# Expert weights in four slots of 4 MB instead of eight of 2 MB, with 32 KB runs, a column step of four, six extra matmuls at the router, and the final norm's weight spread by TensorE

**Profiler page.** The page is one execution under the profiler, slowest core; times in us unless marked ns, Lnnn a source line. Parts: engine busy times, 40 slices in busy tenths (PEclk is TensorE's granted clock), DMA queues, the critical chain, the costliest instruction groups (busy, mean ns, idle before and its releaser), DMA issues.

```text
span 1618.2 us, 22720 instructions
## 1 busy us (share of the span) xinstructions
PE 1249.6 (77%) x9409; PEld 848.5 (52%) x9409; DVE 579.3 (36%) x992; ACT 383.8 (24%) x549; POOL 15.3 (1%) x49
## 2 busy tenths in 40 slices
PE   7999999999999999875755755855756665755854
PEld 6888888888888888742422422422422422422522
DVE  6766776767767654400200200201101102002012
ACT  6444344443434435310100100100100100100101
POOL 0000000000001000000000000000000000000000
PEclk9999999999999999987978987978987978888888
DMA  7655555555556586999999999999999999999996
GB/s 276 187 174 166 157 175 163 167 172 156 165 174 190 181 309 238 361 400 422 428 425 426 427 425 428 426 424 428 426 426 427 425 427 428 423 428 427 423 427 252
DMA packets 151222, 526.31 MB, mean 325 GB/s; under 512 B 11232, under 2 KB 77056, under 8 KB 117888
## 3 DMA queue, kind: packets, MB, share of 16 engines
q1 hardware_dynamic: 145968, 522.97, 81.9%
q10 hardware_dynamic: 5200, 2.57, 0.5%
HBM read 523.42 MB, written 2.10 MB: 325 GB/s over the span
## 4 chain that ended last, share of the span: by engine, by line
PE 54%; DMA 42%; DVE 2%; issue 1%; SPq 1%; ACT 0%; DVEq 0%; ACTq 0%
DMA wslot<-in_w 42%; PE pair L1011 12%; PE pair L1013 12%; PE pair L1012 12%; PE pair L1325 7%; PE four L1269 2%; PE pair L1347 2%; PE four L1360 1%; PE four L1109 1%; DMA wslot<-in_w_in 1%; SPq L575 0%; PE four L1079 0%; PE four L1113 0%; PE four L1097 0%; DVE resid L1889 0%
## 5 line engine op out<-in xcount | busy, mean ns | idle before, releaser
L1325 PE MATMUL pair<-wslot,gates 128*32 128x256 f32 x4096 | 319.6, 481 | 246.3 <-DMA wslot<-in_w 246.3
L1325 PEld LDWEIGHTS pair<-wslot,gates 128*32 128x32 f32 x4096 | 174.2, 137 | 396.1 <-issue 354.7
L1464 DVE TENSOR_TENSOR w_lo<-wslot,w_hi 128x2048 fp32r<-128x2048 f32 x107 | 244.1, 2288 | 48.4 <-ACT w_hi L701 47.6
L701 ACT ACTIVATE w_hi<-wslot 128x2048 fp32r<-128x2048 f32 x107 | 204.8, 1914 | 148.1 <-DMA wslot<-in_w_in 62.0
L1011 PE MATMUL pair<-w_hi,act_hi 128*128 128x512 f32 x576 | 229.1, 398 | 0.0
L1806 DVE SCALAR_TENSOR_TENSOR qa<-qa,pair 128x128 f32<-128x128 f32 x32 | 9.2, 288 | 611.8 <-ACT qa L920 611.8
L1013 PE MATMUL pair<-w_hi,act_lo 128*128 128x512 f32 x576 | 224.7, 390 | 0.0
L1012 PE MATMUL pair<-w_lo,act_hi 128*128 128x512 f32 x576 | 224.1, 389 | 0.0
L1347 PE MATMUL pair<-wslot,qa 128*32 128x512 f32 x992 | 119.6, 611 | 30.7 <-ACT qa L922 18.0
L920 ACT ACTIVATE qa<-pair 128x128 f32<-128x128 f32 x32 | 8.9, 278 | 516.5 <-PE pair L1325 516.5
L1011 PEld LDWEIGHTS pair<-w_hi,act_hi 128*128 128x128 f32 x576 | 108.2, 188 | 23.3 <-issue 2.7
(11 more groups left out here) (263 smaller groups left out, 1043.7 us busy)
## 6 DMA issues: line engine op xcount, KB each, us to landing
wslot<-in_w SPq DMA_DIRECT2D x191, 2048.0 KB, 32.2
wslot<-in_w_in SPq DMA_DIRECT2D x43, 1024.0 KB, 5.1
wslot<-in_w_in SPq DMA_DIRECT2D x128, 256.0 KB, 3.6
wslot<-in_w_out SPq DMA_DIRECT2D x16, 1024.0 KB, 5.0
wslot<-in_w_br_attn SPq DMA_DIRECT2D x8, 1024.0 KB, 5.0
wslot<-in_w_br_hgrn SPq DMA_DIRECT2D x8, 1024.0 KB, 5.0
resid<-in_x SPq DMA_DIRECT2D x4, 512.0 KB, 9.0
resid<-in_x SPq DMA_DIRECT2D x2, 1024.0 KB, 8.3
```

Source lines behind the costliest of these rows:

```text
L701: nc.scalar.activation(w_hi[u % UNITS][:, :, :], w_raw[:, u % UNITS], ACT.Copy).then_inc(hi_ready, 1)
L1325: last = nc.tensor.matmul(hp[c * SL:(c + 1) * SL, 0:2 * P], xg[:, kk, q * SL:(q + 1) * SL], wslot[:, at:other + 1:other - at, k * CH + c * ...
L1464: nc.vector.tensor_tensor(w_lo[u % UNITS][:, :, :], w_raw[:, u % UNITS], w_hi[u % UNITS][:, :, :].bitcast(F32), ALU.subtract)\
```

**Starting point.**

| | before |
|---|---|
| time, median of 3 | 1621.62 us |
| the profiled execution: its time, its span | 1620.0 us, 1618.2 us |
| PE busy, share of the span | 1249.6 us, 77% |
| DVE busy; ACT busy | 579.3 us; 383.8 us |
| HBM read; mean over the span | 523.42 MB; 325 GB/s |
| chain that ended last, by engine | PE 54%, DMA 42%, DVE 2%, issue 1% |
| idle time of PE before L1325, all of it released by weight loads | 246.3 us |
| 64 matmuls of L1325 (half an expert's gate and up) in the chain: the first, the last of all | 3.59 us, 5.38 us |
| expert weight loads: count, size, median time from issue to landing | 191 of 2048 KB, 32.2 us |

**Computes.**

```python
h = h + merged @ w_out[l]
hn = rmsnorm(h, moe_norm_g[l])
h = h + hierarchical_moe(hn, ...)      # top-1 of 4 groups, then top-2 of its 8 experts, per token
return rmsnorm(h, final_norm_g)
# one expert e, for the tokens routed to it:
hb = jax.nn.silu(xb @ w1[e]) * (xb @ w3[e])    # w1, w3: 2048 x 512
y = hb @ w2[e]                                 # w2: 512 x 2048
```

**Change tried.** The eight slots of 2 MB become four of 4 MB in the same memory. An expert is now three loads (gate, up, down), each a whole matrix in runs of 32 KB on a partition. To have such runs in w2 too, partition p takes the rows 4p to 4p+3 of w2, and PE reads the columns of w1 and w3 with a step of four, so that the hidden units come out in that order. The loads of the first two experts and of the last one stay in pieces of a half or less. PE marks three parts of an expert as used where it marked four quarters. Gate and up stand in the lower or the upper half of the PSUM row according to their slots.

At the router, PE runs six matmuls of 256 columns on constants between its logits and the rank sums, into PSUM that nobody reads. The final norm's weight, which a DMA broadcast over 128 partitions (1 MB) after the router's logits, now comes as four rows of 2 KB early, and PE spreads it with four matmuls in the last group, which ACT copies out of PSUM.

```diff
@@ -63,12 +63,15 @@
 SLOTS = 8
-LOADS = 6
-RING = (4, 6, 0, 1, 2, 3, 5, 7)
+BIGS = SLOTS // 2
+LOADS = 3
+BIG_RING = (2, 3, 0, 1)
+PARTS = 3
 CAP = SL
 GX = P // SL
 GROUPS = NE // GX
 LIST = 16
+WARM = 6
 BIG = 1000.0
...
@@ -214,6 +217,7 @@
         fold = cst[:, K_LEV + T:K_LEV + T + NL]
+        fin_g = cst[0:NC, K_LEV + T + NL:K_LEV + T + NL + CH]
...
@@ -476,10 +483,19 @@
         w2_k = w2[0].rearrange("e (k p) n -> e p k n", p=P)
-        def slot_of(n):
-            return RING[n % SLOTS]
+        w2_p = w2[0].rearrange("e (p k) n -> e p k n", p=P)
+        big = wslot[:, :, :].rearrange("p (s h) n -> p s (h n)", h=2)
+        def big_of(n):
+            return BIG_RING[n % BIGS]
+        def gate_at(q):
+            return 0 if big_of(q * LOADS) < big_of(q * LOADS + 1) else P
+        def big_w2(b):
+            return big[:, b, :].rearrange("p (k n) -> p k n", k=4)
...
@@ -564,19 +580,16 @@
-            def load_expert(e, s, at, ahead=0):
-                if s < 4:
-                    src = (w1_p, w3_p)[s % 2][ahead:NE][bass.ds(e, 1), :, (s // 2) * KS:(s // 2 + 1) * KS, :]
-                    dst = slot(at)
-                else:
-                    src = w2_k[ahead:NE][bass.ds(e, 1), :, 2 * (s % 2):2 * (s % 2) + 2, :]
-                    dst = slot_w2(at)
-                sp.dma_start(dst, src.rearrange("a p k n -> (a p) k n")).then_inc(loaded[at], 16)
-            def first_load(at):
-                n = RING.index(at)
-                load_expert(n // LOADS, n % LOADS, at)
+            def load_rows(e, part, b, k, n, there, ahead=0):
+                rows = (w1_p, w3_p, w2_p)[part]
+                dst = big[:, b, :].rearrange("p (k n) -> p k n", k=(KD, KD, 4)[part])[:, k:k + n, :]
+                sp.dma_start(dst, rows[ahead:NE][bass.ds(e, 1), :, k:k + n, :].rearrange("a p k n -> (a p) k n")).then_inc(there, 16)
+            def load_half(n, h):
+                e, part = divmod(n, LOADS)
+                half = (KS, KS, 2)[part]
+                load_rows(e, part, big_of(n), h * half, half, rest_in[n] if h else loaded[big_of(n)])
...
@@ -589,30 +602,51 @@
                     sp.wait_ge(ohT_done, HEADS + ONE)
-                    first_load(4)
+                    load_half(0, 0)
                 if n == 3 * CU - 3:
-                    first_load(6)
+                    load_half(1, 0)
             for u in range(UNITS):
                 sp.wait_ge(unit_used, N_ALL - UNITS + 1 + u)
-                first_load(u)
-            for at in (5, 7):
-                first_load(at)
-            def load_next(e, j):
-                sp.wait_ge(quarter_used, e * 4 + (4 * (j // LOADS) + (1, 1, 2, 2, 3, 4)[j % LOADS]))
-                n = j + SLOTS
-                load_expert(e, n % LOADS, slot_of(n), ahead=n // LOADS)
+                load_half(2 + u // 2, u % 2)
+            for n in (0, 1):
+                load_half(n, 1)
+            for h in range(2):
+                sp.wait_ge(part_used, h + 1)
+                for n in (4, 5):
+                    load_half(n, h)
+            def load_next(e, m):
+                done, part = divmod(m + 2, LOADS)
+                sp.wait_ge(part_used, e * PARTS + (done * PARTS + (2, 2, 3)[part]))
+                b = big_of(6 + m)
+                load_rows(e, m % LOADS, b, 0, (KD, KD, 4)[m % LOADS], loaded[b], ahead=2 + m // LOADS)
             with sp.Fori(0, NE - 2 * GX + 1, GX) as e:
-                for j in range(GX * LOADS):
-                    load_next(e, j)
-            for j in range(GX * LOADS - SLOTS - 1):
-                load_next(NE - GX, j)
-            sp.wait_ge(quarter_used, (NE - GX) * 4 + 4 * 2 + 2)
-            at = slot_of(GX * LOADS - 1)
-            for k, there in ((2, loaded[at]), (3, last_in)):
-                sp.dma_start(slot_w2(at)[:, k % 2, :], w2_k[NE - 1][:, k, :]).then_inc(there, 16)
+                for m in range(GX * LOADS):
+                    load_next(e, m)
+            for m in range(LOADS):
+                load_next(NE - GX, m)
+            gate, up, down = (big_of(GX * LOADS - LOADS + n) for n in range(LOADS))
+            sp.wait_ge(part_used, (NE - 2) * PARTS)
+            load_rows(NE - 1, 0, gate, 0, KS, loaded[gate])
+            sp.wait_ge(part_used, (NE - 2) * PARTS + 2)
+            load_rows(NE - 1, 1, up, 0, KS, loaded[up])
+            load_rows(NE - 1, 0, gate, KS, KS, rest_in[0])
+            load_rows(NE - 1, 1, up, KS, KS, rest_in[1])
+            load_rows(NE - 1, 2, down, 0, 2, loaded[down])
+            for k, there in ((2, rest_in[2]), (3, last_in)):
+                load_rows(NE - 1, 2, down, k, 1, there)
+            def load_expert(e, s):
+                if s < 4:
+                    src = (w1_p, w3_p)[s % 2][bass.ds(e, 1), :, (s // 2) * KS:(s // 2 + 1) * KS, :]
+                    dst = slot(s)
+                else:
+                    src = w2_k[bass.ds(e, 1), :, 2 * (s % 2):2 * (s % 2) + 2, :]
+                    dst = slot_w2(s)
+                sp.dma_start(dst, src.rearrange("a p k n -> (a p) k n")).then_inc(rest_in[s], 16)
...
@@ -853,6 +887,7 @@
             act.dma_start(wr[:, :, NG:NR], w_router_expert[0].rearrange("(k p) n -> p k n", p=P)).then_inc(r_in, 16)
+            act.dma_start(fin_g, final_norm_g.rearrange("(c n) -> c n", c=NC)).then_inc(g3_in, 16)
             act.dma_start(br[:, 0:NG], b_router_group[0:1, :].to_broadcast([P, NG])).then_inc(r_in, 16)
...
@@ -897,8 +932,6 @@
                 hn_copy(NC - 1, slice(b, b + 1))
-            act.wait_ge(hg_ready, NC + 1)
-            act.dma_start(norm_g[:, :], final_norm_g.rearrange("(a d) -> a d", a=1).to_broadcast([P, D])).then_inc(g3_in, 16)
...
@@ -915,14 +948,18 @@
                     yp = pair[1][:, q % 2, :]
-                    act.wait_ge(quarter_used, g * (4 * GX) + (4 * q + 2))
+                    act.wait_ge(part_used, g * (PARTS * GX) + (PARTS * q + 2))
                     act.wait_ge(ghid_ready, g * GX + q + ONE)
-                    nc.scalar.activation(geh, hp[:, 0:P], ACT.Tanh, scale=0.5).then_inc(ge_exp, 1)
+                    if closing and q == 1:
+                        for c in range(NC):
+                            act.wait_ge(g3_spread, c + 1)
+                            nc.scalar.activation(norm_g[:, c * CH:(c + 1) * CH], four[:, c, :], ACT.Copy).then_inc(g3_ready, 1)
+                    nc.scalar.activation(geh, hp[:, gate_at(q):gate_at(q) + P], ACT.Tanh, scale=0.5).then_inc(ge_exp, 1)
                     act.wait_ge(ghT_ready, g * GX + (q + 1) + ONE)
                     nc.scalar.activation(ghT, hp[:, 2 * P:3 * P], ACT.Copy, scale=0.5).then_inc(ghT_copied, 1)
                     if closing and q == GX - 1:
                         break
-                    act.wait_ge(quarter_used, g * (4 * GX) + (4 * q + 4))
+                    act.wait_ge(part_used, g * (PARTS * GX) + (PARTS * q + 3))
                     for c in (0, 1):
...
@@ -1247,6 +1284,8 @@
+            for _ in range(WARM):
+                nc.tensor.matmul(pair[0][:, 1, 0:T], ident, cst[:, K_ATT:K_ATT + T], start=True, stop=True)
             pe.wait_ge(mask_ready, 1)
...
@@ -1257,7 +1296,7 @@
-                pe.wait_ge(loaded[slot_of(n)], g * (16 * GX * LOADS // SLOTS) + 16 * (n // SLOTS + 1))
+                pe.wait_ge(loaded[big_of(n)], g * (16 * GX * LOADS // BIGS) + 16 * (n // BIGS + 1))
             def group(g, closing=False):
...
@@ -1308,15 +1347,26 @@
                     if closing and q == 1:
+                        pe.wait_ge(g3_in, 16)
+                        for c in range(NC):
+                            nc.tensor.matmul(four[:, c, :], bc(ident[0:NC, c:c + 1], [NC, P]), fin_g, start=True, stop=True)\
+                                .then_inc(g3_spread, 1)
+                    if closing and q == 2:
+                        pe.wait_ge(g3_ready, NC)
                         for c in range(NC):
                             take_rows(0, c)
                     if closing and q == GX - 1:
                         before_last()
                     pe.wait_ge(ghT_copied, g * GX + q + ONE)
                     for half in range(2):
-                        for m in range(2):
-                            wait_load(g, LOADS * q + 2 * half + m)
-                        at, other = slot_of(LOADS * q + 2 * half), slot_of(LOADS * q + 2 * half + 1)
+                        for n in (LOADS * q, LOADS * q + 1):
+                            if half == 0:
+                                wait_load(g, n)
+                            elif q < 2:
+                                pe.wait_ge(rest_in[n], 16)
+                            elif closing and q == GX - 1:
+                                pe.wait_ge(rest_in[n % LOADS], 32)
+                        at, other = sorted((big_of(LOADS * q), big_of(LOADS * q + 1)))
                         for k in range(KS):
...
@@ -1324,9 +1374,9 @@
                                     hp[c * SL:(c + 1) * SL, 0:2 * P], xg[:, kk, q * SL:(q + 1) * SL],
```

(46 more changed lines are left out.)

**Outcome.** Run time went up by 3.9%.

The change made the kernel slower: 1684.9 us median of four runs (1683.15 to 1685.3), beside 1621.57 us for the kernel before on the same chip. The ratio is 1.0389, 95% interval 1.0376 to 1.0402. That is 63 us more, where 12 us less was forecast.

A forecast was written before the change was run, and what follows sets the result against it. The prediction took the kernel as bound by weight loads from about 690 us to the last expert. From 1621.6 us it subtracted 10.4 us for longer runs and 1 us for an earlier refill: 1610 us, range 1604 to 1619.

The forecast's parts named there:

- bound by its weight loads: From about 690 us to the last expert: DMA engines busy at a share of 1.01, moving 427 GB/s.
- Longer runs: Weight loads of experts 2 to 30: 9 ns saved per run, 0.36 us per expert, 10.4 us in all.
- The six matmuls keep the clock up for the first gather: At the router: first gather 3.8 instead of 5.4 us, refill 1.6 us earlier, counted as 1 us.
- The ring should stay fed: After gate and up land: 19.6 us of loads queued, PE needs 2 x 3.6 us, about 13 in a group's first expert.
- If PE reads a step of four at half speed: Strongest slower case, with run length giving nothing: 1630 us; chance 0.06 for all slower outcomes.
- the two ends: Half-speed PE reads cost 3.6 us before the first refill and 5.4 us after the last gate and up load.

**Why the prediction was wrong.**

The forecast was 1610 us (1604 to 1619), with 0.84 on faster. The kernel took 1684.9 us.

**The main cause.** Taking every fourth float32 column of w1 and w3 doubled PE's time for an expert's gate and up, 64 matmuls in 7.4 us instead of 3.6 us, and the ring of four 4 MB slots had too little slack to carry that over the start of each group of four experts. With adjacent columns and everything else as changed, the kernel took 1609.03 us (its hidden units no longer meet their rows of w2, so its output is another one, from the same amount of work): the step costs 75.9 us in the new ring. The same step in the old ring of eight 2 MB slots gave 1623.94 us, beside 1621.29 us for the kernel before at the same time. By medians:

| | adjacent columns | every fourth column |
|---|---|---|
| eight slots of 2 MB | 1621.3 us | 1623.9 us |
| four slots of 4 MB | 1609.0 us | 1684.9 us |

Neither of the two made the kernel slower by more than 2.7 us without the other. (The upper right kernel also has 16 KB runs in w2 for 8 KB, which at an estimated 9 ns a run is worth 16 x 9 ns x 32 = 4.6 us; the step itself costs some 7 us there. The lower row also has the six extra matmuls and the other spread of the norm's weight; neither of its kernels differs from the other in these.)

**How 3.8 us per half become 76 us.** At a group's start PE scatters the last group's results and gathers the rows of the new one. When it comes to the first expert's gate and up, both have already landed, and at most two loads of 4 MB are left in the queue. The next load needs a slot that this expert still holds in full. In the kernel after, PE started these matmuls at 1050.6 us and was through at 1069.4 us, 18.8 us later (7.4 + 3.8 + 0.2 + 7.4). What was left in the queue lasted only until 1063.0 us, 12.4 us from PE's start; behind that the share of the DMA engines was 0.01. With adjacent columns the same work took 11.3 us, and the share was 1.01 over it. In the old ring with the step of four, the first 64 of these matmuls already give back two slots, 7.4 us after their start, and the share was 1.00 to 1.01 as well.

Against the kernel with adjacent columns, the time from one group's gather to the next rose from 116.7 us (583.3 us over five groups) to 124.2 us (620.8 us over five), 7.5 us each. That is close to the 6.8 us for which the engines were idle in one group. The 76 us between the two kernels are 14.2 us up to the second group's gather (798.8 beside 784.6 us), 37.5 us in the five groups behind it, 7.9 us up to the last group's gather, and 16.4 us from there to the end. At the end no wait for a load is left in the chain of the kernel after from 1615.2 us on: it goes through the gate and up of the last two experts in full, 14.7 and 14.8 us. With adjacent columns the last load in the chain lands at 1588.9 us, and only 8 matmuls of w2 are left to do then.

**Step by step.**
- The kernel is bound by its weight loads from about 690 us: right before the change, and the reason why PE's idle time looked free.
- Longer runs (stretches that lie in one piece in HBM) save 9 ns a run, 10.4 us in all: right. With adjacent columns the changed kernel came to 1609.03 us, 12.3 us under the kernel before, for 10.4 us by the runs and 1.1 us by the earlier start; with w2 back in 8 KB runs it took 1617.07 us, 8.0 us more. The number of loads does not seem to count: an expert took 29.4 us both in three loads (w2 in 8 KB runs) and in six (gate, up and w2 in 16 KB runs), with 48 runs per DMA engine either way.
- The six matmuls keep the clock up for the first gather, worth 1 us: the gather did take 3.8 us instead of 5.4 us, and the granted clock between 680 and 700 us was 1.00 instead of 0.92. But it also started later. With adjacent columns the first gate and up began at 684.0 us, 1.1 us earlier than before; in the kernel after they began at 685.5 us, 0.4 us later than before, so there the term was worth nothing. In the old ring, without these matmuls and with the step of four, the gather took 5.45 us. No run had the six matmuls alone, so their part is likely and not isolated.
- The ring should stay fed, as 19.6 us of loads are queued and PE needs 2 x 3.6 us, about 13 us in a group's first expert: this is the step that failed. It took PE's time at adjacent columns for granted and checked the ring with it. It also counted the queue from the landing of gate and up, but PE comes to them later: when it started, 12.4 us were left, and with 2 x 7.4 us and the gather between it needed 18.8 us. The DMA engines stood idle for 6.8 us, and a group took 7.5 us more.
- If PE reads a step of four at half speed, 1630 us: half speed is what the step brought, but the case was folded into 0.06 for all of slower, and it was priced at the two ends alone, 3.6 and 5.4 us. Its price in the stage between was left at zero because the stage was held to be bound by loads. The step cost 75.9 us in the new ring, 67 us more than those two terms. So the mechanism of the cost was named, and its size and its path through the ring were missed.

**What a column step costs.** With a step of two, one matmul of gate and up took 388 ns by the median and the kernel 1609.89 us; with adjacent columns it was 379 ns and 1609.03 us, with a step of four 632 ns and 1684.9 us. The Trainium skill, "SBUF — State Buffer", section "Door 1: The DMA port swizzle", tells of 16-byte cachelines in SBUF, at full bandwidth for accesses that stay in one line, with at least two hits per line needed. By that rule a step of two float32 (two hits) is free and a step of four (one hit) is not; the medians agree but for the 9 ns of the step of two. The same paragraph puts the free stride of float32 at four. A step of four elements took 632 ns here, so if that is how it is meant, the measurement decides against it.

**What to carry to other kernels.**

Idle time of an engine in a transfer-bound stage is free only while the slots come back in time. Before slowing that engine, find the place where it is latest (here the first expert of a group), add up its work there until it releases a slot, and compare that with the time of the loads still queued. With half as many slots of twice the size, PE here had to finish 128 matmuls before a release instead of 64, so check the two changes together.

A layout that gives the DMA long runs must be paid by the engine that reads it: measure a row of matmuls with the new access pattern first. Here 64 matmuls in a row would have shown 7.4 instead of 3.6 us; the time of a single one (632 instead of 379 ns) says less, since they overlap.

**What was not expected of the hardware.**

The slowed matmul does not follow TensorE's clock. In the kernel after, two windows inside one expert, at granted clocks of 0.50 (1.2 GHz) and 1.00 (2.4 GHz), show 40 matmuls in 4.26 us and 92 in 10.13 us, 0.11 us each in both:

```profile
1081.90:1086.20 4.30, 4.26 (x40) 1.76 (x44) 0.00 (x0) 0.00 (x0) 0.00 (x0) 0.50 1.11 480
...
1086.50:1096.70 10.20, 10.13 (x92) 3.13 (x84) 0.00 (x0) 0.01 (x1) 0.00 (x0) 1.00 0.98 424
```

The kernel with adjacent columns shows 48 matmuls in 5.07 us at a granted clock of 0.50, 0.11 us each, and 84 in 4.82 us at 0.94, 0.06 us each:

```profile
1109.43:1114.50 5.07, 5.07 (x48) 2.66 (x52) 0.00 (x0) 0.00 (x0) 0.00 (x0) 0.50 1.04 446
1114.50:1119.40 4.90, 4.82 (x84) 2.72 (x76) 0.00 (x0) 0.02 (x1) 0.00 (x0) 0.94 1.01 435
```

So the step of four makes these matmuls at 2.4 GHz as slow as adjacent columns at 1.2 GHz, and costs next to nothing on top at 1.2 GHz. This would fit a limit in the reading of the operand and not in the array, which was not tested by itself.

The price of a run was much the same from 8 KB to 32 KB. By the time between two groups' gathers, an expert took 29.54 us with 64 runs per DMA engine (the kernel before), 29.37 us with 48 (the old ring with 16 KB runs in w2) and 29.17 us with 24 (32 KB runs, adjacent columns), which is 8 to 11 ns a run. The kernel with 32 KB runs and adjacent columns moved 432 GB/s over 200 us, the one with 8 and 16 KB runs 427. The Trainium skill, "DMA: Bandwidth & Descriptors", section "Where 436 GB/s comes from", puts the ceiling of the SBUF ports that transfers go through at 435.2 GB/s. Both rates lie just below it.
